# Prompt attention: one more pair of units in flight, and the inversion of a pair's sums set one step ahead

### What is the reference?

```
s2 = (jnp.einsum('btgrd,bgtkd->btgrk', qf, kg) * scale
      - slopes[None, None, :, :, None] * d2[:, :, :, None, :])
p2 = _masked_softmax(s2, (d2 >= 0)[:, :, :, None, :])
o_s = jnp.einsum('btgrk,bgtkd->btgrd', p2, vg)
...
s = jnp.einsum('btgrd,bkgd->btgrk', q, kw) * NSA_DH ** -0.5 - slopes[:, :, None] * d[:, None, None, :]
p = _masked_softmax(s, ok[:, None, None, :])
return jnp.einsum('btgrk,bkgd->btgrd', p, vw)
...
o_n = gates[:, :, 0] * o_c + gates[:, :, 1] * o_s + gates[:, :, 2] * o_w
```

### What does the change do?

Three loops change. TensorE makes the scores of pair 2 before the loop and those of pair n + 3 in iteration n. ScalarE takes the exponentials of pair 1 before the loop and of pair n + 2 in it. VectorE adds the bias of pair 1 and inverts the sums of pair 0 before the loop; in iteration n it adds the bias of pair n + 2, inverts the sums of pair n + 1 and multiplies pair n. The inversion is a function of its own with a semaphore of its own, `i_ok`, in place of the wait right behind it, and it waits for the multiplications that last read its two places of the ring of eight. The number of buffers and banks is unchanged.

```
--- before.py
+++ after.py
@@ -436,8 +436,8 @@
             sem, ("cs_out", "cs_ok", "ce_ok", "cp_ok", "cpt_out", "cpt_ok"))
         hb_free, hb_ok, s_out, s_ok, e_ok, f_ok, t_out, ta_ok, td_ok = map(
             sem, ("hb_free", "hb_ok", "s_out", "s_ok", "e_ok", "f_ok", "t_out", "ta_ok", "td_ok"))
-        pv_out, op_out, osq_ok, ov_ok, ss_out, orr_ok, mg_t = map(
-            sem, ("pv_out", "op_out", "osq_ok", "ov_ok", "ss_out", "orr_ok", "mg_t"))
+        pv_out, i_ok, osq_ok, ov_ok, ss_out, orr_ok, mg_t = map(
+            sem, ("pv_out", "i_ok", "osq_ok", "ov_ok", "ss_out", "orr_ok", "mg_t"))
         ld_k = [[sem(f"ld_k{n}{h}") for h in range(2)] for n in range(2)]
         ld_k2 = sem("ld_k2")
         ld_v, v_free, dt_out, dt_act, dt_dve, dq_ok = map(sem, ("ld_v", "v_free", "dt_out", "dt_act", "dt_dve", "dq_ok"))
@@ -1375,9 +1375,10 @@
             keep_busy(6, 4)
             pe.wait_ge(mod_ok, 10)
             block_turns()
+            scores(2)
             for n in range(NU // 2):
-                if n + 2 < NU // 2:
-                    scores(n + 2)
+                if n + 3 < NU // 2:
+                    scores(n + 3)
                 weights(n)
                 if n % 8 == 0:
                     block_values(n // 8)
@@ -1905,9 +1906,10 @@
             expo(0)
             a.wait_ge(cpt_out, 1)
             a.activation(cpt[:, 0, :], bank[6][:, :], ACT.Copy).then_inc(cpt_ok, 1)
+            expo(1)
             for n in range(NU // 2):
-                if n + 1 < NU // 2:
-                    expo(n + 1)
+                if n + 2 < NU // 2:
+                    expo(n + 2)
                 transposed(n)
                 if n % 8 == 2 and n >= 8:
                     out_squares(n // 8 - 1)
@@ -2381,12 +2383,17 @@
                     v.tensor_tensor_reduce(sc[u % 8][:, 0:w], bank[u % 4][:, 0:w], hb[:, 2 * r + g, SEQ - w:SEQ], 1.0, 3e38,
                                            ALU.add, ALU.min, smn[:, u % 8:u % 8 + 1]).then_inc(s_ok, 1)
 
-            def gated(n):
-
-                r, br, t, _ = ATT[2 * n]
+            def inverted(n):
+
                 f = (2 * n) % 8
                 v.wait_ge(e_ok, 2 * n + 2)
-                link(v.reciprocal(sfac[:, f:f + 2], srs[:, f:f + 2]))
+                behind(v, f_ok, 2 * n - 6)
+                v.reciprocal(sfac[:, f:f + 2], srs[:, f:f + 2]).then_inc(i_ok, 1)
+
+            def gated(n):
+
+                r, br, t, _ = ATT[2 * n]
+                v.wait_ge(i_ok, n + 1)
                 for u in (2 * n, 2 * n + 1):
                     g = ATT[u][3]
                     w, head = (t + 1) * P, (1 + br) * G * R + g * R + r
@@ -2414,9 +2421,13 @@
             block_weights()
             v.wait_ge(cpt_out, 2)
             v.tensor_copy(cpt[:, 1, :], bank[7][:, :]).then_inc(cpt_ok, 1)
+            biased(1)
+            inverted(0)
             for n in range(NU // 2):
+                if n + 2 < NU // 2:
+                    biased(n + 2)
                 if n + 1 < NU // 2:
-                    biased(n + 1)
+                    inverted(n + 1)
                 gated(n)
                 transposed(n)
                 if n % 8 == 2 and n >= 8:
```

More of the change, by code:

```diff
@@ L2382, in biased, with inverted @@
                                            ALU.add, ALU.min, smn[:, u % 8:u % 8 + 1]).then_inc(s_ok, 1)
+            def inverted(n):
+                f = (2 * n) % 8
+                v.wait_ge(e_ok, 2 * n + 2)
+                behind(v, f_ok, 2 * n - 6)
+                v.reciprocal(sfac[:, f:f + 2], srs[:, f:f + 2]).then_inc(i_ok, 1)
             def gated(n):
                 r, br, t, _ = ATT[2 * n]
-                f = (2 * n) % 8
-                v.wait_ge(e_ok, 2 * n + 2)
-                link(v.reciprocal(sfac[:, f:f + 2], srs[:, f:f + 2]))
+                v.wait_ge(i_ok, n + 1)
                 for u in (2 * n, 2 * n + 1):
```

### What does the profiler show before the change?

One profiled execution on the slowest core, in us unless ns is written; L12 is line 12 of the kernel. 1 busy time (PEld: TensorE's weight loads), 2 busy tenths in 40 slices (PEclk: granted clock), 3 DMA queues, 4 the chain that ended last, 5 costly groups with the idle time before them and its releaser, 6 DMA issues.

```text
span 968.7 us, 17136 instructions
## 1 busy us (share of the span) xinstructions
PE 895.4 (92%) x6878; PEld 749.4 (77%) x6878; DVE 346.0 (36%) x814; ACT 361.0 (37%) x748; POOL 328.9 (34%) x263
## 2 busy tenths in 40 slices
PE   2899999899977998887889999999999999999998
PEld 0545867687744545765679899999999999999997
DVE  2306414334748885633421453222222222300001
ACT  4115043513344786544242453333333333121120
POOL 0031230402359100433526454333333332425240
PEclk9799989999989999999899999999999999999999
DMA  9932442307455500783818322333333322342430
GB/s 315 348 151 88 157 147 87 135 1 185 116 175 148 151 2 1 220 253 95 212 45 273 76 66 88 87 89 88 88 87 88 89 87 83 83 122 76 131 84 24
DMA packets 129480, 117.29 MB, mean 121 GB/s; under 512 B 13923, under 2 KB 107812, under 8 KB 129172
## 3 DMA queue, kind: packets, MB, share of 16 engines
q1 hardware_dynamic: 124682, 100.64, 34.6%
q0 software_dynamic: 4720, 15.55, 5.1%
HBM read 110.88 MB, written 9.45 MB: 124 GB/s over the span
## 4 chain that ended last, share of the span: by engine, by line
PE 82%; DVE 6%; DMA 4%; ACT 3%; issue 2%; POOL 1%; SPq 1%; DVEq 0%; ACTq 0%; POOLq 0%
PE bank L1559 15%; PE bank L1560 15%; PE bank L1561 15%; PE bank L912 6%; PE bank L1023 3%; PE bank L1244 3%; PE bank L1005 3%; PE bank L991 3%; PE bank L998 3%; DMA z<-in_w_ada_dram 2%; PE bank L1361 2%; PE bank L957 2%; PE bank L1331 1%; POOL room_r L788 1%; PE bank L1039 1%
## 5 line engine op out<-in xcount | busy, mean ns | idle before, releaser
L1560 PE MATMUL bank<-feat_r,ring_r 128*128 128x272 f32 x672 | 193.7, 288 | 0.0
L1559 PE MATMUL bank<-qk_r,ring_r 128*128 128x272 f32 x672 | 193.5, 288 | 0.0
L1561 PE MATMUL bank<-qk_r,ring_r 128*128 128x272 f32 x672 | 193.2, 288 | 0.0
L881 POOL TENSOR_TENSOR ring_r<-ring,ring_r 128x1024 fp32r<-128x1024 f32 x44 | 108.9, 2478 | 146.6 <-ACT ring_r L2001 146.6
L1561 PEld LDWEIGHTS bank<-qk_r,ring_r 128*128 128x128 f32 x672 | 126.5, 188 | 0.0
L1559 PEld LDWEIGHTS bank<-qk_r,ring_r 128*128 128x128 f32 x672 | 126.3, 188 | 0.0
L1560 PEld LDWEIGHTS bank<-feat_r,ring_r 128*128 128x128 f32 x672 | 126.0, 187 | 0.0
L2001 ACT ACTIVATE ring_r<-ring 128x1024 fp32r<-128x1024 f32 x44 | 46.2, 1052 | 90.1 <-DMA ring<-in_w_gate_dram 88.8
L858 POOL DMA_DIRECT2D z<-in_cache_kv_dram x64 | 34.2, 536 | 117.8 <-PE bank L912 78.8
L2609 DVE SCALAR_TENSOR_TENSOR z<-bank,conv,z 128x511 f32<-128x511 f32 x22 | 16.5, 750 | 133.8 <-ACT z L2028 133.8
L912 PE MATMUL bank<-cs,room 128*128 128x128 f32 (+3 forms) x296 | 42.3, 286 | 18.9 <-DMA room<-in_nsa_norm_dram 11.6
(11 more groups left out here) (478 smaller groups left out, 2008.9 us busy)
## 6 DMA issues: line engine op xcount, KB each, us to landing
ring<-in_w_ada_dram SPq DMA_DIRECT2D x8, 2048.0 KB, 8.9
ring<-in_w_up_dram SPq DMA_DIRECT2D x22, 512.0 KB, 3.8
ring<-in_w_gate_dram SPq DMA_DIRECT2D x22, 512.0 KB, 3.8
ring<-in_w_in_dram SPq DMA_DIRECT2D x3, 2048.0 KB, 9.1
room<-in_cache_kv_dram SPq DMA_DIRECT2D x32, 192.0 KB, 3.5
ring<-in_cache_kv_dram SPq DMA_DIRECT2D x27, 192.0 KB, 4.7
z<-in_w_ada_dram SPq DMA_DIRECT2D x2, 2048.0 KB, 20.4
z<-in_cache_kv_dram POOLq DMA_DIRECT2D x64, 64.0 KB, 4.7
```

The costliest lines, as they stand in the source:

```text
L881: pool.tensor_tensor(rounded(low), low, high_part(high), ALU.subtract).then_inc(u_split, 1)
L1559: pe.matmul(dst, rounded(high), rounded(x_high), start=first, stop=False)
L1560: pe.matmul(dst, rounded(high), rounded(x_low), start=False, stop=False)
L1561: return pe.matmul(dst, rounded(low), rounded(x_high), start=False, stop=last)
```

### How long did it take before?

| | |
|---|---|
| time, median of 3 executions | 966.14 us (961.53 to 969.94) |
| span of the profiled execution, its own time | 968.7 us |
| PE busy in the span | 895.4 us (92%) |
| PEld busy | 749.4 us (77%) |
| DVE busy | 346.0 us (36%) |
| ACT busy | 361.0 us (37%) |
| POOL busy | 328.9 us (34%) |
| chain that ended last | PE 82%; DVE 6%; DMA 4%; ACT 3%; issue 2% |
| mean granted clock of TensorE | 0.974 |

### What did the forecast say?

It took TensorE as nearly the bound in prompt attention: 4.4 us of waits at most, less about 1 us of filling and remaining waits, gives 3.2 us; 966.1 - 3.2 = 963 us, range 958 to 969.

### Did it help?

Run time went up by 1.2%.

The changed kernel took 976.3 us (median of 6 executions, 973.68 to 981.12), the kernel before 965.3 us (961.53 to 969.94): a ratio of 1.0119, 95% interval 1.0084 to 1.0155. It is slower by 1.2%, some 11 us, outside the range of the forecast. A second measurement, on another occasion, gave a ratio of 1.0056 (1.0007 to 1.0105): the two differ by half a per cent, and what both intervals hold is a loss of 0.84 to 1.05%. In every ratio executions more than 1.5% above the fastest of their kernel are left out as slow, among them one of 1748.92 us in the second measurement.

The account below looks back on a forecast made before the run.

Parts of the forecast that it names:

- TensorE nearly bounds the stage: Prompt attention, about 304 to 376 us: TensorE nearly the bound, clock 1.00, idle only 5.45 us in all.
- The step that failed: Prompt attention: VectorE finds the scores of the pair after next already in a bank, removing transposes' waits for the multiplication.
- VectorE's wait for the narrow scores behind the value products: Prompt attention: 3.2 us, taken as the other side of TensorE's waits and not to be added.
- the 4.4 us of waits for multiplied weights: Prompt attention: TensorE's waits for multiplied weights, 3.5 and 0.9 us, which the change can take away at most.
- The waits of the narrow kind: Prompt attention: TensorE's 3.5 us of waits for multiplied weights, part of the 4.4 us to be taken away.
- The strongest way to the other side, 974 us: VectorE's order holds multiplications behind a later pair's bias and inversion, 0.25 us in 32 pairs, 8 us; called unlikely.
- The filling: Before the first multiplication: one more pair of biases, two passes of about 0.55 us, some 1.2 us, mostly absorbed.
- waits that stay: Prompt attention: waits not removed, taken off the 4.4 us together with filling, less about 1 us.

### Why was the prediction wrong?

It forecast 963 us, 3 us less than before, and the kernel took 976.3 us (ratio 1.0119, interval 1.0084 to 1.0155).

The pairs of units come in fours of growing width, t = 0 to 3 with 128 to 512 keys. The stage is prompt attention, 77.8 us before and 86.0 and 88.8 us in two profiles of the changed kernel; its beat is the time that eight pairs take. The value products are the matrix products that end every four pairs.

The main cause: TensorE waits for VectorE's multiplication at one place in every four pairs, at the transposes of the t = 1 pair, and the deeper lead changed what stands around that place. TensorE now has only the narrowest scores to make meanwhile (0.49 us) instead of the widest (1.13 us), and VectorE has the widest bias to do ahead of the multiplication (0.68 us a unit) instead of the third (0.55 us). In two beats at the same place TensorE's wait grew from 0.80 to 1.57 us; 0.64 us of the difference are the shorter scores and 0.12 us is VectorE's side. In the other block of every eight pairs a wait of 0.65 us came up where there was none. Together that is 1.4 us in eight pairs, which took 19.8 us instead of 18.5 us. With the multiplication moved ahead of the bias at these places alone, in 8 of 32 iterations, and the deeper lead and the early inversion kept, eight pairs took 17.7 us and the kernel 963.9 us, 0.9967 (0.9927 to 1.0008) of the kernel before.

Point by point:

- That TensorE nearly bounds the stage was right. It idled 0.9 us in 20 us before and 2.2 us after: there was little to win here and more to lose.
- The step that failed: that VectorE, with everything one pair further ahead, finds the scores it needs already in a bank, and so has the weights multiplied when TensorE comes. Scores and bias both moved by one pair, and the four banks hold two pairs, so the distance between them stayed. VectorE's wait for the narrow scores behind the value products rose from 3.2 to 6.9 us. With the copies of the t = 0 pairs moved to ScalarE, the widest bias waited for its own scores with the deeper lead (0.45 us) as with the old one (0.54 us), only that with the deeper lead it stands ahead of the multiplication. What the deeper lead does give is exponentials that are done in time. In the order before, VectorE waited for none at its inversion; with the old lead and the multiplication moved at the same 8 places eight pairs took 17.8 us, against 17.7 us with the deeper one.
- So the 4.4 us of waits for multiplied weights that were to go did not. The waits of the narrow kind alone grew from 3.5 to 9.4 us. They end with the multiplication, and a bias was left before it, now a wider one, while TensorE's own work there became less.
- The strongest way to the other side, 974 us, named the right place, a multiplication held behind a later pair's bias, but not what changes there. It took the pairs as alike, where they differ by a factor of four in width, and it counted VectorE's side alone. The delay is not 0.25 us in each of 32 pairs but some 0.65 us (half of 19.83 - 18.51) in each of 8 places, and most of it comes from TensorE's shorter scores. That its time came near the measured one is in part luck.
- The filling, the bias of one more pair ahead of the first multiplication, was put at 1.2 us, most of it absorbed. This term was about right. With the multiplication moved at the 8 places, at a clock of 1.00, the stretch from the start of the stage to the first value products took 13.3 us with the deeper lead and 12.7 us with the old one: 0.6 us. (The sum took off 1.2 us for filling and waits that stay, where its words say about 1.)
- The clock was no term of the sum. The stage took 77.8 us before, and 86.0 and 88.8 us in two profiles of the changed kernel, with stretches at a granted clock of 0.50. With two products of TensorE whose result nobody reads put into each of the 8 stalls, the clock was 1.00 and the stage 83.3 us. Of the 8.1 and 11.0 us by which the stage grew, then, 5.4 us are the order of work and the filling, and 2.7 and 5.6 us the lower clock. Of these, 1.3 and 1.1 us fall ahead of the first value products, where kernels without the long stalls had a low clock too, so that part may be chance; the rest, 1.4 and 4.4 us, came behind stalls. This rests on one or two profiles of each kernel. The totals don't show it: the ratio to the kernel before was 1.0052 with the idle products, and 1.0119 and 1.0056 without.
- The early inversion isn't to blame. Without it the kernel with the deeper lead took 979.1 us and 20.1 us for eight pairs.

The Trainium skill, TensorE: Matmul & The Clock Gate, section "Architectural detail: the array is 16× 32×32, not 1× 128×128", says that VectorE and ScalarE take their instructions strictly first in, first out. The trace agrees: the multiplication of the t = 1 pair started at 352.67 us, right behind the two bias passes and the inversion written before it, and with the multiplication moved ahead of the bias it started right behind the copy. The same page, section "A second HAM failure mode: psum-queue depth-cycling", describes a kernel in which short, frequent idle times of TensorE between groups of products make its clock go to and fro. The trace agrees in kind: behind the first block of value products, the five kernels that took 19.5 us or more for eight pairs and had nothing in the stalls had stretches at 0.50, in all six profiles; the two with such unread products there, and all that took 18.5 us or less, had none.

### What carries over to other kernels?

To run one more step ahead helps only a wait whose two ends move apart. Write down, for each engine, which item stands between the released wait and the instruction that the bounding engine needs; where items differ in size, do it for every phase of the pattern and not for the mean. Put the work that the bounding engine waits for ahead of the work for later items, at least where the two engines have just met: with the multiplication moved so, eight pairs took 0.7 us less at the old lead and 2.1 us less at the deeper one, and between the two leads only 0.1 us was left. And count the bounding engine's side too: a step of lead also moves the work that it has to do while it waits. Judge such changes by the beat and the length of the stage, and read the clock beside them. In two profiles of the kernel before, at full clock, the stage repeated to 0.02 us; in two of the changed kernel the beat repeated at 19.8 us, but the stage was 86.0 and 88.8 us with the clock. The total of one kernel spreads over 8 us and more.

### What did the hardware show that was not expected?

- Half clock behind waits of no more than 2 us each: after two stretches of 2 us in which TensorE was busy for 0.95 and 1.06 us, sixteen products took 3.75 us instead of 2.30 us. Not every such beat is followed by it: of the changed kernel's eight blocks of value products one ran slow in one profile and three in the other. All four stand behind one of the longer waits (1.57 to 1.99 us, eight in the two profiles), none behind a wait of 0.65 us. What picks four of the eight isn't settled by these runs.
- Work that nobody needs can shorten a stage: with two products of TensorE whose result nobody reads in each of eight stalls the clock stayed at 1.00 and the stage took 83.3 us, against 86.0 and 88.8 us. In the total time this isn't shown: the ratio to the kernel before was 1.0052 (1.0017 to 1.0087), against 1.0119 (1.0084 to 1.0155) and 1.0056 (1.0007 to 1.0105).
- Five products of 256 columns in single precision took 2.4 us at a clock of 1.00, two took 1.1 us.
